# Clearing the expert row table inside the dense layer, and k-tiles of 128 consecutive inner columns for the first expert

**Trace summary.** How to read it: one execution, slowest core, us unless ns; L and a number is a source line. 1 busy time by engine, 2 the same in 40 slices (tenths; PEclk the granted TensorE clock), 3 DMA queues, 4 the chain that set the end, 5 groups by cost and what they waited for, 6 DMA issues and landing times.

```text
span 1241.1 us, 35955 instructions
## 1 busy us (share of the span) xinstructions
PE 1193.5 (96%) x16815; PEld 954.6 (77%) x16815; DVE 417.8 (34%) x553; ACT 296.2 (24%) x490; POOL 98.7 (8%) x141
## 2 busy tenths in 40 slices
PE   8999999999999959999999999999999999999896
PEld 8998997888888857757787886578896585675573
DVE  5976846666645466502002011011010020020032
ACT  5885344455534445200000000000000000000001
POOL 4034201200000200110000000000000000000000
PEclk9999999999999979899999999999999999999998
DMA  9835012755555952699999999999999999999993
GB/s 312 272 136 170 1 35 72 235 182 192 197 180 166 367 197 94 261 390 407 390 404 391 409 404 392 408 391 392 408 390 391 405 395 391 392 405 408 401 396 125
DMA packets 141946, 370.97 MB, mean 299 GB/s; under 512 B 13520, under 2 KB 57280, under 8 KB 141792
## 3 DMA queue, kind: packets, MB, share of 16 engines
q1 hardware_dynamic: 131248, 345.03, 73.7%
q0 software_dynamic: 6256, 20.71, 4.6%
q10 hardware_dynamic: 4288, 2.87, 0.7%
HBM read 353.21 MB, written 15.34 MB: 297 GB/s over the span
## 4 chain that ended last, share of the span: by engine, by line
PE 85%; DMA 8%; DVE 2%; SPq 1%; ACT 1%; issue 1%; POOL 1%; DVEq 0%; POOLq 0%; ACTq 0%
PE ps L1523 83%; DMA over<-in_moe_w_gu 3%; DMA sk<-in_sw_sinks 3%; DMA over<-in_moe_w_down 2%; SPq L393 1%; DMA raw<-in_dn_w_in 1%; ACT ps L641 1%; PE ps L1881 0%; PE ps L1654 0%; DVE lo L968 0%; POOL lnrs L474 0%; DVE x L1020 0%; POOL DT L500 0%; DVE x L1030 0%; DVE x L1495 0%
## 5 line engine op out<-in xcount | busy, mean ns | idle before, releaser
L1462 DVE TENSOR_TENSOR actE<-sgE,ps 128x768 f32<-128x768 f32 (+1 forms) x24 | 34.0, 1415 | 600.7 <-ACT sgE L901 600.7
L1523 PE MATMUL ps<-over,xgT 128*32 128x256 f32 (+1 forms) x4272 | 223.1, 363 | 5.4 <-DMA over<-in_moe_w_gu 3.5
L1523 PE MATMUL ps<-xT_both,hi 128*128 128x256 f32 (+1 forms) x896 | 221.5, 327 | 2.6 <-DVE xT_both L976 2.5
L1523 PE MATMUL ps<-raw,xgT 128*32 128x256 f32 (+1 forms) x4272 | 221.0, 363 | 2.8 <-DMA raw<-in_moe_w_gu 1.2
L1523 PEld LDWEIGHTS ps<-over,xgT 128*32 128x32 f32 x4272 | 166.5, 110 | 56.4 <-issue 9.4
L1523 PEld LDWEIGHTS ps<-raw,xgT 128*32 128x32 f32 x4272 | 161.8, 110 | 57.6 <-issue 3.9
L968 DVE TENSOR_TENSOR lo<-raw,hi 128x2048 fp32r<-128x2048 f32 x62 | 144.4, 2331 | 113.2 <-ACT hi L622 93.2
L1523 PE MATMUL ps<-xT_both,lo 128*128 128x256 f32 x624 | 175.5, 281 | 0.0
L1523 PEld LDWEIGHTS ps<-xT_both,hi 128*128 128x128 f32 x896 | 150.6, 190 | 17.6 <-issue 3.2
L622 ACT ACTIVATE hi<-raw 128x2048 fp32r<-128x2048 f32 x62 | 118.8, 1917 | 115.3 <-PE ps L1523 109.3
L901 ACT ACTIVATE sgE<-ps 128x768 f32<-128x768 f32 (+1 forms) x24 | 18.2, 758 | 438.6 <-PE ps L1523 438.6
(11 more groups left out here) (317 smaller groups left out, 1135.3 us busy)
## 6 DMA issues: line engine op xcount, KB each, us to landing
raw<-in_moe_w_gu SPq DMA_DIRECT2D x118, 512.0 KB, 11.8
over<-in_moe_w_gu SPq DMA_DIRECT2D x118, 512.0 KB, 12.7
raw<-in_moe_w_down SPq DMA_DIRECT2D x86, 512.0 KB, 10.4
over<-in_moe_w_down SPq DMA_DIRECT2D x76, 512.0 KB, 10.6
raw<-in_moe_w_gu SPq DMA_DIRECT2D x60, 384.0 KB, 11.1
over<-in_moe_w_gu SPq DMA_DIRECT2D x60, 384.0 KB, 9.5
raw<-in_ffn_w_gu SPq DMA_DIRECT2D x44, 512.0 KB, 4.5
raw<-in_dn_w_in SPq DMA_DIRECT2D x32, 512.0 KB, 8.6
```

Of the source, the lines that this page charges most:

```text
L1462: dve.tensor_tensor(turned_act(c, actE[:, q, :]).rearrange("p g t b -> p g b t"), sgE[:, q, 0:n_].rearrange("p (g b t) -> p g b t", g=GROU ...
L1523: return pe.matmul(dst, lhsT, rhs, start=start, stop=stop)
```

**Starting point.**

| what | value |
|---|---|
| median of 3 runs | 1244.56 us (1244.37 to 1245.19) |
| the profiled execution | 1242.81 us, span 1241.1 us |
| PE busy | 1193.5 us (96%) |
| DVE, ACT, POOL busy | 34%, 24%, 8% |
| chain that ended last | PE 85%, DMA 8%, of it sk<-in_sw_sinks 3% |
| DMA | 370.97 MB, mean 299 GB/s |

**Computes.**

```python
for layer in range(DEPTH):                      # DEPTH = 2
    if layer < N_A_LAYERS:
        h = deltanet_mixer(x, ...)
    else:
        k_sh, v_sh = shared_kv(x, w_kv_shared)
        h = sliding_window_mixer(x, k_sh, v_sh, sw_w_q[i], sw_sinks[i], sw_w_out[i])
    x = layer_norm(DEEP_ALPHA * x + h, ln_g[layer, 0], ln_b[layer, 0])
    if layer % 2 == 0:
        h = dense_swiglu(x, ffn_w_gu[j], ffn_w_down[j])     # 1024 -> 2 x 2816 -> 1024
    else:
        h = moe_swiglu(x, moe_w_router[j], moe_w_gu[j], moe_w_down[j])
    x = layer_norm(DEEP_ALPHA * x + h, ln_g[layer, 1], ln_b[layer, 1])
```

**Patch.** GpSimd issues the clear of `xe` after the third pair of the dense layer and ahead of its part of LayerNorm 1, where it was issued behind LayerNorm 1 and behind the loads of the LayerNorm vectors. For expert 0 alone, k-tile t now holds inner columns 128t to 128t+127, where it held columns t, t+8, t+16 and so on: the slice of `x` read as stationary operand is contiguous, and partition p of a gate/up unit reads row 128t+p of the weight, where it read row 8p+t. Sizes, counts and the other experts stay.

```diff
+        mgu_first = moe_gu[0][0].rearrange("(k p) n -> p k n", p=P)
...
-                        s = mgu_v[e][:, t, FF * half + D * c:FF * half + D * c + WIDTHS[c]]
+                        rows = mgu_first if n < GU_E and it is None else mgu_v[e]
+                        s = rows[:, t, FF * half + D * c:FF * half + D * c + WIDTHS[c]]
...
-            norm(1)
+            pool.wait_ge(ffn_act, 3)
             rows = E * (1 + LATE) * CAP // P
             pool.dma_start(xe.rearrange("(k r) d -> r k d", r=P), zeros.unsqueeze(1).to_broadcast([P, rows, D])).then_inc(xe_clear, 16)
+            norm(1)
...
-                        last = mm(ps[:, 6 + i, q * CAP:(q + 1) * CAP], x[:, b, :].rearrange("p (f k) -> p k f", k=KD)[:, 4 * i + q, :],
+                        last = mm(ps[:, 6 + i, q * CAP:(q + 1) * CAP], x[:, b, (4 * i + q) * P:(4 * i + q + 1) * P],
                                   oneh[:, b, :], b == 0, b == 1)
```

**Effect.** Faster: a run takes 1.8% less time than it did.

| | before | after |
|---|---|---|
| median of 4 runs | 1244.88 us (1244.37 to 1247.76) | 1222.99 us (1222.42 to 1223.86) |
| the profiled execution | 1242.81 us | 1223.34 us |
| span of the profiled execution | 1241.1 us | 1221.6 us |

The ratio is 0.982, with a 95% interval of 0.9803 to 0.9837: 21.9 us off. The gain of 1.8% is clear of the noise, and small: under 2%. The two profiled spans differ by 19.5 us.

A forecast was written before the change was run, and what follows sets the result against it. The prediction took TensorE as the bound in early attention, with one hole, and DMA and TensorE as both nearly saturated in the experts. Its terms, 13.4 + 2 + 2 - 0.5 = 16.9 us, gave 1227.7 us, between 1222 and 1236.

The forecast's parts named there:

- The hole and the clock behind it: Early attention: TensorE's 13.4 us wait for VectorE's biased scores goes, and about 2 us at clock 0.50 after it come back.
- The one-hot products: First expert: 36 matmuls at 222 ns take 8 us; a contiguous operand at about 190 ns saves about 2 us.
- Through the experts to the end: Experts: TensorE's earlier start restarts the DMA stream earlier, so the gains pass through to the end; no separate size.
- The cost in the dense layer: Dense layer: the clear shares DMA engines with weights, units in hand bridge most of it; 0 to 2 us, counted 0.5.
- its strongest rival: Dense layer: the clear's 4 KB packets starve 1 KB weight packets, TensorE idles 23 us, about 1250 us; slower overall given 0.05.
- The other weight rows: First expert: reading other rows of its weights moves the same bytes; nothing counted.

**Why the prediction was right in direction and range, and short by 5 us.**

**The main cause.** The time fell by 21.9 us, where 16.9 us were forecast. The 8 KB of attention sinks were queued on GpSimd's DMA queue behind a 9216 KB clear, and landed when the clear did: the clear was issued at 405.2 us and landed after 38.8 us, at 444.0 us, the sinks at 408.7 + 35.4 = 444.1 us. VectorE waited 20.0 us for them and TensorE 13.4 us for VectorE. With only the two issues exchanged, and the clear still running through attention for 43.3 us, the sinks landed in 5.2 us, the wait of TensorE was gone, and the kernel took 1230.01 us for 1245.03 us; from the end of the dense layer to the router it took 93.56 us, and 93.54 us with the clear moved away. With only the clear moved into the dense layer it took 1228.92 us. So 15 to 16 of the 21.9 us come from the order of one queue. The rest comes from making the stationary operand of the first expert's one-hot products contiguous.

The Trainium skill, "DMA: Bandwidth & Descriptors", section "Two DMAs through the same engine are not ordered", says that within one queue of a DMA engine descriptors start in order; its section "Queues, rings and completion order" says that an engine goes round between the queues that have work. The trace of the kernel before agrees with both: the sinks landed 0.2 us after the clear that stood ahead of them in their queue, while weights on SyncE's queue went on landing beside the clear, in 12.2 us for 512 KB in the median.

**The hole and the clock behind it: right.** The prediction counted 13.4 us of wait and about 2 us for the granted clock of 0.50 (1.2 GHz) that followed it. The stretch from the end of the dense layer to the router went from 108.91 to 93.56 us, 15.35 us less, of which 13.4 us are the wait. The other 1.95 us are the clock: TensorE took up work at 448.69 us and the clock stayed at 0.50 until 452.61 us, so 3.92 us of work went at half clock, which at full clock would be an estimated 1.96 us. The prediction had read 3 us at 0.50, which make 1.5 us; its 2 us came out right. The size is not fixed: with the k-tiles alone changed, after a wait of 13.5 us, the clock stayed at 0.50 for 5.6 us of work.

**The one-hot products: right mechanism, term too small.** The prediction gave 2 us for making the stationary operand contiguous. It divided 8 us by 36 matmuls, from two coarse stretches, to get 222 ns for a product, and set against it the 190 ns that a contiguous load lasts. The kernel has 32 such matmuls, not 36 (each stretch counts those that reach over its edge), and 36 times 32 ns are 1.2 us, not 2. Above all, duration is not spacing: the 32 products took 7.91 us before, 247 ns apart, and 3.77 us after, 118 ns apart, though the load itself only went from 335 to 192 ns. Contiguous loads of 192 ns began 112 ns apart, so they overlapped. From the first position product to the first expert product the time fell by 4.13 us. The timeline of the kernel before would have told it: in the dense layer contiguous 128x128 loads of 190 ns each begin in turn 116 and 230 ns apart, beside matmuls of 256 and 512 columns. The prediction also noted the clock of 0.50 under part of the products. It cost these products nothing: strided loads began 236 to 242 ns apart at 1.00 and at 0.50.

The Trainium skill, "SBUF — State Buffer", section "Door 1: The DMA port swizzle", in its note on cachelines, says that SBUF serves lines of 16 bytes and that an access which crosses to a new line pays, so that 4 fp32 values can be strided for free. The old slice took every eighth fp32 value, 32 bytes apart, and the traces agree that it pays: 335 ns a load, for 192 ns with the contiguous slice.

**The clock that the strided loads cost: left out.** The prediction saw the clock fall to 0.50 under these products but gave it no price beyond them. In the kernel before it was still at 0.50 from 521 to 524 us, so the first expert began at half clock: its first chunk took 23.61 us, and 21.91 us with the contiguous operand, 1.70 us less. With the clear moved alone the clock still fell, and the chunk took 23.45 us; with the contiguous operand alone the clock stayed at 1.00, and the chunk took 21.91 us. TensorE was recorded as busy all through the products in both versions, so the busy share did not foretell the clock. With the 4.13 us this makes 5.8 us for the k-tiles; alone they measured 5.7 us (1239.38 for 1245.03 us), where the prediction had 2.

**Through the experts to the end: right.** From the first chunk to the last activation product the two traces take 653.22 and 653.01 us, with 399 GB/s from 560 to 1150 us in either. As was forecast, an earlier start of TensorE restarts the stream of weights earlier: the load that ended the stream's pause was issued at 525.4 us before and at 506.1 us after, 19.3 us earlier, and by 19.3 us the first activation product of the experts came earlier too.

**The cost in the dense layer: right that it is small; none shows.** The prediction counted 0.5 us and priced its strongest rival, weights starved by the clear's larger packets, at 1250 us. With the clear moved alone the dense layer took 160.44 us from its first activation product to its end, as before. The weights did land later, 11.3 us for 4.1 us after their issue, and TensorE still had no wait, so the buffers in hand were enough. The extra 2.1 us of the dense layer in the trace of the changed kernel (162.54 us) are not the clear's: they are a pace of 11.31 us a pair of units for 11.09 us, which holds from the first pair on, before the clear is issued, and also shows in three kernels whose clear was not moved.

**The other weight rows: right, nothing counted.** With the operand contiguous and the weight rows left in the old order, which leaves out the matching of rows and no work, the kernel took 1237.66 us, against 1239.38 us with both; the intervals overlap.

By terms: 13.4 + 1.95 + 4.13 + 1.70 = 21.2 us, for the 21.9 us of the medians (the two traces differ by 19.5 us, with the 1.9 us of the dense layer against them); the prediction's 16.9 us lack about 2 us on the products and 1.7 us on the clock behind them, and carry 0.5 us of cost that did not come.

**What to carry to other kernels.**

A small transfer that something waits for should be issued ahead of a bulk one on the same queue; moving that one issue was worth 15.0 us here, and moving the whole clear of 9.4 MB to another stage 16.1 us, which the intervals don't tell apart. Full DMA engines did no harm here in the dense layer or in attention: in neither did TensorE wait for weights beside the clear. The strided stationary operand cost more here than its longer load: it spaced out the matmuls, and the clock that fell under them stayed low into the next stage, so the short stage was worth more than its own time, 5.8 us for 4.1 us. To price a change of a load, take the spacing of instructions from the timeline, not the duration of one.

**What the runs showed of the hardware that was not expected.**

- Two paces of the same dense matmuls at a granted clock of 1.00, 11.09 and 11.31 us a pair (2%), each constant over the gate/up pairs. Both occur among the kernels with the clear in the dense layer and among those without. The cause stays open.
- A stage in which TensorE is busy all the time at full clock can still lose it: under 32 products 247 ns apart it fell from 1.00 to 0.50, and under the same 32 at 118 ns it stayed at 1.00.
- Strided 128x128 fp32 loads (every eighth value) lasted about 335 ns and began 236 to 242 ns apart at a granted clock of 1.00 and of 0.50 alike; contiguous ones lasted 192 ns and began 112 ns apart at 1.00.
- Weights on another queue kept moving 4.27 MB beside 9.44 MB of the clear in 34 us, with the DMA engines at 404 GB/s in all.
